# Which array half the next head's product uses, in the states loop and in the recurrence

## The chip, the cores and the metric

The kernel runs on the 8 cores of one Trainium2 chip. Each core computes 128 of the 1024 tokens of the output, and no core waits for another. The metric is the device time of the slowest core in microseconds (us). A profile is of one execution on that core. TensorE (PE in the profile) multiplies, with its weight loads on a row of their own (PEld); VectorE is DVE, ScalarE is ACT, GpSimd is POOL, and SP issues most DMAs.

## The reference, cut to what matters

The model is a Fourier mixer with a feed-forward block, then an RWKV-7 mixer with a feed-forward block, all in fp32. The change touches only the recurrence of the RWKV-7 mixer, which the reference writes as a scan over tokens, for 16 heads of 64 and two directions:

```python
def step(state, inp):
    r_t, w_t, k_t, v_t, a_t, b_t = inp
    sa = jnp.einsum('zbhij,zbhj->zbhi', state, a_t)
    state = (state * w_t[..., None, :]
             + sa[..., :, None] * b_t[..., None, :]
             + v_t[..., :, None] * k_t[..., None, :])
    y_t = jnp.einsum('zbhij,zbhj->zbhi', state, r_t)
    return state, y_t
```

## The kernel before

The scan is done in chunks of 64 tokens. Within a chunk the products of the decayed a, b, k, r with each other (Gram matrices of 64 x 64, masked to a triangle) give a unit triangular system; its 16 x 16 diagonal blocks are inverted by substitution on DVE, after a trip through DRAM that lays the blocks on partitions, and the rest of the system is solved by a short Neumann series of matrix products. Two heads share the 128 partitions: the even one has rows 0 to 63, the odd one rows 64 to 127. The list `half` holds these two slices. A product whose operands lie in rows `half[g]` and whose output lies in partitions `half[a]` of PSUM uses that row half and that column half of the array.

Stage one, `states` (from line 1326), finds the state that enters the core's own tokens. It runs over eight tiles of two heads (`each_tile`, `body(i, early, mid, late, linked)`), pipelined over iterations: `early` prepares the vectors of tile i+2, `mid` forms the L Gram of tile i+1, `late` does the rest of tile i, `linked` walks the chain over 14 chunk positions for tile i-1. `within` (line 2227) makes for one tile the transposes A and B and the Gram matrices R and L, each in two groups g = 0, 1 that fill the two banks of `pg`; for R and L, g is the head, so one group has one row half, and `c % 2` alternates the column half. ACT copies A and B out (`take`, line 1745), DVE masks R and L out (line 1960). `merge` (line 2245) makes the series M, Y0 to Y3 with `for h in half` inside, so both halves alternate, and then the operators O in four groups, of which each has one row half for the products AR x Y3 and both column halves; the K x I products (line 2282) then add to the same bank. DVE takes each group (`operator`). `link` (line 2286) multiplies one operator with the running state; ACT's `carry` puts the state back into SBUF for the next link. In PE's program one link stands between any two pieces of other work, and each link waits for the carry before it. The order on every engine is written out by hand in its `body`: on DVE V_A (a times the decays), mask R 0, V_B (b), mask R 1, V_K (k, the last operand of the tile), mask L 0 and 1, then the vectors of tile i+2 and the substitution; PE's L Gram waits for V_K, and so does ACT's `squares`.

Stage two, `recurrence` (line 2801), computes the outputs of the core's own two chunks for 16 pairs of direction and tile. PE forms for chunks 0 and 1 the Gram products (`gram`, 64 rows by all 128 columns, eight groups, first all of the even heads, then all of the odd ones) into two banks of `pg`, and the transposes (`turn`) into `py`. DVE masks each group with two multiplies. SP's `exchange` sends the blocks of the even heads after 8 of the 16 multiplies and those of the odd heads after 16, reads them back as `sub`, and after DVE's substitution writes the inverse and reads it into `DI` and `DIt` with 16 DMAs; for chunk 1 these also wait for the product U of chunk 0. DVE masks three groups of chunk 1 ahead of `substitute(0)` and five behind it, and runs `substitute(1)` ahead of the first add of the series. Then for each chunk PE runs `merge` and `advance`: the product M, X, three Neumann products U1 to U3, U, S (the new state) and y. `small` (line 2961) makes the products of one stage, eight in a row for one head parity and then eight for the other; X, S and y use all rows and one column half for eight in a row. All queues are in order: what stands behind a wait on an engine waits too.

## Time and profile before

| | us |
|---|---|
| median of three timed runs | 1997.23 (1995.05 to 2026.62) |
| profiled execution | 1971.44 |
| its span on the slowest core, core 0 | 1969.7 |
| other cores | 1955.6 to 1964.6 |
| PE busy | 1724.0 (88%) |
| DVE busy | 1025.2 (52%) |
| ACT busy | 647.2 (33%) |
| states loop, tiles, from about | 1271 to 1663 |
| recurrence, from about | 1671 to 1794 |

[...] An fp32 product is counted as two MATMUL instructions, a transpose as one. In a timeline the first number is the start in us from the start of the span and the second the time from the first start to the last end of the merged instructions; the bracket at the end is the idle time before them and what ended it.

### The profile page before, as it was taken

Reading aid. Unit: us, or ns where it says so; the run is one execution under the profiler, and the core shown is the slowest. Engines: PE = TensorE matmul, PEld = TensorE weight load, DVE = VectorE, ACT = ScalarE, POOL = GpSimd, SP = SyncE. Lnnn points to the kernel's source line nnn. Section 1 sums busy time; section 2 is a strip of 40 time slices with the busy share of each in tenths; the row PEclk is TensorE's granted clock in tenths of the full one; section 3 lists DMA queues with packets and bytes.
Section 4 is the critical chain, followed back from the end, with each engine's and each line's share of the span. In section 5 each row is a group of like instructions: output and inputs, shape, how many; then the busy total and the mean of one; then the engine's idle time right before and its main releaser. Section 6 shows DMA issues by size and latency. Waiting matters only on the chain. (4 is left out here: it accounts for less than half of the span.)

```text
span 1969.7 us, 30602 instructions; the slowest of 8 cores (1955.6 to 1969.7 us)
## 1 busy us (share of the span) xinstructions
PE 1724.0 (88%) x12913; PEld 1432.5 (73%) x12913; DVE 1025.2 (52%) x1577; ACT 647.2 (33%) x1053; POOL 395.0 (20%) x274
## 2 busy tenths in 40 slices
PE   2987999999999999997799866788888886896898
PEld 1776777888888888776578754667777774796897
DVE  6555253435343433437899705755545476534354
ACT  4224221212221222213456503344444552021243
POOL 2142323322432242210000245111111101200000
PEclk9898999999999999998899985777777785577899
DMA  6042102201220121023413234111111211205694
GB/s 193 22 141 64 43 22 65 65 29 36 65 64 8 57 64 54 11 87 86 129 28 101 67 126 125 40 30 35 35 34 35 45 22 39 38 13 149 215 303 151
DMA packets 207226, 144.49 MB, mean 73 GB/s; under 512 B 106367, under 2 KB 189439, under 8 KB 207090
## 3 DMA queue, kind: packets, MB, share of 16 engines
q1 hardware_dynamic: 201938, 125.36, 22.9%
q0 software_dynamic: 5152, 17.18, 3.1%
q8 instruction: 102, 1.67, 0.4%
q14 instruction: 34, 0.28, 0.1%
HBM read 123.05 MB, written 19.47 MB: 72 GB/s over the span
## 5 line engine op out<-in xcount | busy, mean ns | idle before, releaser
L109 PE MATMUL f_up<-l_x_hi,f_w_hi 128*128 128x512 f32 x704 | 281.5, 400 | 3.9 <-DVE f_t L902 3.9
L110 PE MATMUL f_up<-l_x_lo,f_w_hi 128*128 128x512 f32 x704 | 280.6, 399 | 0.0
L111 PE MATMUL f_up<-l_x_hi,f_w_lo 128*128 128x512 f32 x704 | 280.3, 398 | 0.0
L893 DVE TENSOR_TENSOR f_up<-f_up,everywhere 128x1024 f32<-128x1024 f32 x44 | 54.1, 1230 | 285.5 <-PE f_up L111 285.5
L109 PEld LDWEIGHTS f_up<-l_x_hi,f_w_hi 128*128 128x128 f32 x704 | 133.6, 190 | 36.8 <-issue 4.5
L111 PEld LDWEIGHTS f_up<-l_x_hi,f_w_lo 128*128 128x128 f32 x704 | 133.6, 190 | 32.6
L110 PEld LDWEIGHTS f_up<-l_x_lo,f_w_hi 128*128 128x128 f32 x704 | 133.7, 190 | 32.4 <-issue 0.2
L725 ACT ACTIVATE f_t<-f_up,l_taps 128x1024 f32<-128x1024 f32 x44 | 53.0, 1205 | 316.5 <-DVE f_up L893 316.5
L109 PE MATMUL f_dn<-f_a_hi,f_wo_hi 128*128 128x512 f32 x352 | 139.8, 397 | 15.5 <-DVE everywhere L916 8.7
L795 POOL TENSOR_TENSOR f_w_lo<-l_ff_w,f_w_hi 128x1024 fp32r<-128x1024 f32 x42 | 109.2, 2621 | 166.3 <-ACT f_w_hi L717 166.3
L110 PE MATMUL f_dn<-f_a_lo,f_wo_hi 128*128 128x512 f32 x352 | 138.9, 395 | 0.0
L111 PE MATMUL f_dn<-f_a_hi,f_wo_lo 128*128 128x512 f32 x352 | 138.6, 394 | 0.0
L916 DVE TENSOR_TENSOR everywhere<-f_dn,everywhere 128x512 f32<-128x512 f32 x176 | 114.6, 684 | 24.8 <-PE f_dn L111 24.0
L899 DVE SCALAR_TENSOR_TENSOR f_t<-f_up,l_taps,f_t 128x1023 f32<-128x1023 f32 x44 | 56.4, 1281 | 124.8 <-ACT f_t L725 124.0
L801 POOL TENSOR_TENSOR f_a_lo<-f_t,f_a_hi 128x1024 fp32r<-128x1024 f32 x20 | 47.8, 2405 | 319.4 <-ACT f_a_hi L735 319.4
L717 ACT CAST f_w_hi<-l_ff_w 128x1024 fp32r<-128x1024 f32 x42 | 43.9, 1049 | 160.7 <-DMA l_ff_w<-ffn_in 160.4
L109 PEld LDWEIGHTS f_dn<-f_a_hi,f_wo_hi 128*128 128x128 f32 x352 | 67.3, 191 | 32.5 <-DVE everywhere L916 10.9
L1771 ACT ACTIVATE st_SV<-st_pc,st_onward 64x64 f32<-64x64 f32 x208 | 63.9, 307 | 77.0 <-PE st_pc L2294 74.1
L2294 PE MATMUL st_pc<-st_SV,st_ops 128*64 128x64 f32 x448 | 45.3, 291 | 45.9 <-ACT st_SV L1771 23.4
L111 PEld LDWEIGHTS f_dn<-f_a_hi,f_wo_lo 128*128 128x128 f32 x352 | 67.1, 191 | 14.4
L110 PEld LDWEIGHTS f_dn<-f_a_lo,f_wo_hi 128*128 128x128 f32 x352 | 67.2, 191 | 14.1
L2294 PEld LDWEIGHTS st_pc<-st_SV,st_ops 128*64 128x64 f32 x448 | 28.3, 170 | 61.6 <-ACT st_SV L1771 26.5
(552 smaller groups left out, 3654.5 us busy)
## 6 DMA issues: line engine op xcount, KB each, us to landing
l_ff_w<-ffn_in SPq DMA_DIRECT2D x44, 512.0 KB, 6.3
everywhere<-ffn_in SPq DMA_DIRECT2D x16, 1024.0 KB, 14.1
f_wo<-ffn_out SPq DMA_DIRECT2D x11, 1024.0 KB, 5.5
l_ff_wo<-ffn_out SPq DMA_DIRECT2D x11, 1024.0 KB, 15.2
l_ff_w<-ffn_in SPq DMA_DIRECT2D x6, 1024.0 KB, 13.8
l_mix_w<-w_rkv SPq DMA_DIRECT2D x10, 512.0 KB, 3.8
fn_x<-fnet_fold SPq DMA_DIRECT2D x8, 512.0 KB, 5.1
fn_xr<-x_feat SPq DMA_DIRECT2D x8, 512.0 KB, 4.0
```

Of the source, the lines that this page charges most:

```text
L109: pe.matmul(out, whi, xhi, start=first, stop=False)
L110: pe.matmul(out, whi, xlo, start=False, stop=False)
L111: return pe.matmul(out, wlo, xhi, start=False, stop=last)
L717: act.copy(w_hi[u][i][:, :, :], w[i][:, :, :]).then_inc(s_whi, 1)
L725: act.activation(t[u][i][:, :].rearrange("p (a b) -> p a b", a=2), up[i][:, :, :], ACT.Identity, bias=c[:, bass.ds(k, 1), 3], scale=c[:, b ...
L795: pool.tensor_tensor(w_lo[u][i][:, :, :], w[i][:, :, :], f32(w_hi[u][i][:, :, :]), ALU.subtract).then_inc(s_wlo, 1)
L801: pool.tensor_tensor(a_lo[u][:, :], t[u][1][:, :], f32(a_hi[u][:, :]), ALU.subtract).then_inc(s_alo, 1)
L893: dve.tensor_tensor(flat, flat, rstd[:, :], ALU.mult).then_inc(s_scl, 1)
L899: dve.scalar_tensor_tensor(t[u][i][:, 1:S], flat[:, 0:S - 1], c[:, bass.ds(k, 1), 0], t[u][i][:, 1:S], ALU.mult, ALU.add).then_inc(s_conv, 1)
L916: dve.tensor_tensor(h[:, n, cc], dn[g % 4][:, :], h[:, n, cc], ALU.add).then_inc(s_add, 1)
L1771: act.activation(SV[q][half[hh], n + 1, hh, :], pc[half[hh], :], ACT.Copy, scale=onward[half[hh], t, n:n + 1]).then_inc(s["carry"], 1)
L2294: mm = pe.matmul(pc[half[hh], :], ops[q][:, n, hh, :], SV[q][:, n, hh, :], start=True, stop=True)
```

## The change

The change reorders products and moves some waits with them; what is computed is the same. In the diff, X and S (whose loops change as in `small`), the pairs of banks by name and ACT's order of the transposed copies are left out.

In the states loop, `within` keeps only the transposes. The new `triangles` makes R or L for both heads together, with the head as the inner loop, into both banks, and waits first until both banks are free. In `merge` the O groups become two pairs: the products of both heads alternate, and so do their K x I products. PE's program has a link after each half of A and of B instead of after each of A and B, then R whole, a link, L whole, a link. ACT's copies of A and B are cut in the same way, and `squares` moves behind the fourth carry.

In the recurrence, `gram` and `turn` work on four or eight heads of both parities at a time, in pairs of banks (`pg` and `pq`, `py` and `pm`). `small`, X, S, y and the `ask` products have the head parity as their inner loop. Both halves of SP's exchange wait for all 16 multiplies of the chunk. DVE masks four groups of chunk 1 ahead of the substitution instead of three. PE's `merge` also waits for all transposed copies.

```diff
--- before.py
+++ after.py
@@ -1742,13 +1742,12 @@
-                def take(kind, dst, i):
-                    for g in range(2):
-                        at = place[kind, i, g]
-                        act.wait_ge(s["gram"], at + 1)
-
-                        after(act, s["merge"], M_N * i)
-                        act.copy(dst[:, PAIRED[g]], pairs(pg[:, at % 2, 0:size(UNITS[g]), :])).then_inc(s["ga"], 1)
+                def take(kind, dst, i, g):
+                    at = place[kind, i, g]
+                    act.wait_ge(s["gram"], at + 1)
+                    after(act, s["merge"], M_N * i)
+                    act.copy(dst[:, PAIRED[g]], pairs(pg[:, at % 2, 0:size(UNITS[g]), :])).then_inc(s["ga"], 1)
@@ -1857,19 +1856,17 @@
                         act.wait_ge(s["vt_out"], 16)
-                    if late:
-                        take("A", slots(AR)[:, :, 0::3, :], i)
-                    steps(0)
-                    if late:
-                        take("B", pairs(BT[:, :, :]), i)
-                    steps(1)
+                    for n, (kind, dst) in enumerate((("A", slots(AR)[:, :, 0::3, :]), ("B", pairs(BT[:, :, :])))):
+                        for g in range(2):
+                            if late:
+                                take(kind, dst, i, g)
+                            steps(2 * n + g)
                     if early:
                         squares(t)
                         if t == 0:
                             act.wait_ge(s["rows"], 128)
                             act.copy(bias[:, :], raw_bias[:, :]).then_inc(s["set_a"], 1)
                             act.copy(rows[:, :], raw_rows[:, :]).then_inc(s["set_a"], 1)
-                    steps(2, 3)
                     if i == KT - 2:
@@ -2231,16 +2228,32 @@
                         pe.wait_ge(s[sem], value)
-                    for n in range(size(PAIRED[g]) if kind in "AB" else 0):
+                    for n in range(size(PAIRED[g])):
                         c = 2 * (PAIRED[g].start + n)
                         mm = pe.transpose(pg[:, at % 2, 2 * n:2 * n + 2, :].rearrange("p h t -> p (h t)"),
                                           x[:, "AB".index(kind), c:c + 2, :].rearrange("p c t -> p (c t)"), idn[:, :])
-                    for c in range(NPOS if kind in "LR" else 0):
-
-                        lhs, rhs = (1, 0) if kind == "L" else (0, 2)
-                        mm = pe.matmul(pg[half[c % 2], at % 2, c // 2, :], x[half[g], lhs, c, :], x[half[g], rhs, c, :],
-                                       start=True, stop=True)
                     mm.then_inc(s["gram"], 1)
+                def triangles(kind, t):
+                    x = abk[t % 2]
+                    pe.wait_ge(s["dve"], V_N * t + V_N)
+                    lhs, rhs = (1, 0) if kind == "L" else (0, 2)
+                    for g in range(2):
+                        at = place[kind, t, g]
+                        if at >= 2:
+                            sem, value = taken[fills[at - 2]]
+                            pe.wait_ge(s[sem], value)
+                    for c in range(NPOS):
+                        for g in range(2):
+                            at = place[kind, t, g]
+                            mm = pe.matmul(pg[half[c % 2], at % 2, c // 2, :], x[half[g], lhs, c, :], x[half[g], rhs, c, :],
+                                           start=True, stop=True)
+                            if c == NPOS - 1:
+                                mm.then_inc(s["gram"], 1)
@@ -2264,23 +2277,30 @@
                             pe.wait_ge(s["gd"], taken["R", t, 1][1])
+                        if kind == "O" and g % 2 == 0:
+                            continue
                         for n in range(size(UNITS[gg])):
                             j = UNITS[gg].start + n
                             if kind == "O":
-                                h = half[g % 2]
                                 for a in range(2):
-                                    pe.matmul(pm[half[a], at % 2, n, :], AR[h, j, a, :], Y3[h, j, :], start=n == 0, stop=False)
+                                    for odd, h in enumerate(half):
+                                        pe.matmul(pm[half[a], (at - 1 + odd) % 2, n, :], AR[h, j, a, :], Y3[h, j, :], start=n == 0,
+                                                  stop=False)
                                 continue
                             for h in half:
                                 mm = pe.matmul(pm[h, at % 2, n, :], factors[kind][0][h, j, :], factors[kind][1][h, j, :],
                                                start=True, stop=True)
                         for j in range(UNITS[gg].start, UNITS[gg].stop) if kind == "O" else ():
-
-                            hh, c = j % 2, j - j % 2 + g % 2
-                            mm = pe.matmul(pm[half[1 - hh], at % 2, j - UNITS[gg].start, :], x[:, 2, c, :], one[:, hh, :], start=False,
-                                           stop=j + 2 >= UNITS[gg].stop)
+                            for odd in range(2):
+                                hh, c = j % 2, j - j % 2 + odd
+                                mm = pe.matmul(pm[half[1 - hh], (at - 1 + odd) % 2, j - UNITS[gg].start, :], x[:, 2, c, :], one[:, hh, :],
+                                               start=False, stop=j + 2 >= UNITS[gg].stop)
+                                if not odd and j + 1 == UNITS[gg].stop:
+                                    mm.then_inc(s["merge"], 1)
                         mm.then_inc(s["merge"], 1)
@@ -2396,22 +2416,17 @@
                         pe.wait_ge(s["soft"], 2)
+                    for kind in "AB":
+                        for g in range(2):
+                            if late:
+                                within(kind, i, g)
+                            one_link()
                     if late:
-                        within("A", i, 0)
-                        within("A", i, 1)
+                        triangles("R", i)
                     one_link()
-                    if late:
-                        within("B", i, 0)
-                        within("B", i, 1)
+                    if mid:
+                        triangles("L", i + 1)
                     one_link()
-                    for g in range(2):
-                        if late:
-                            within("R", i, g)
-                        one_link()
-                    for g in range(2):
-                        if mid:
-                            within("L", i + 1, g)
-                        one_link()
                     if early:
...
@@ -2856,7 +2873,7 @@
                     for hh in range(2):
-                        sp.wait_ge(s["tri"], 16 * n + 8 + 8 * hh)
+                        sp.wait_ge(s["tri"], 16 * n + 16)
                         for k in range(NB):
@@ -2940,34 +2957,39 @@
                 def gram(n, q):
-                    for g in range(8):
-                        hh, j0 = g // 4, 4 * (g % 4)
-
-                        after(pe, s["tri"], 16 * n + 2 * g - 2)
+                    for u in range(4):
+                        bank = pairs_of_banks[u % 2]
+                        after(pe, s["tri"], 16 * n + 4 * u - 4)
                         for k in range(4):
-                            mm = pe.matmul(pg[:, g % 2, k, :], BK[q][half[hh], j0 + k, :, :],
-                                           G[q][half[hh], j0 + k, hh, :, :], start=True, stop=True)
-                        mm.then_inc(s["gram"], 1)
+                            for hh in range(2):
+                                mm = pe.matmul(bank[hh][:, k * P:(k + 1) * P], BK[q][half[hh], 4 * u + k, :, :],
+                                               G[q][half[hh], 4 * u + k, hh, :, :], start=True, stop=True)
+                                if k == 3:
+                                    mm.then_inc(s["gram"], 1)
                 def turn(n, q):
-                    for g in range(4):
-                        hh, j0 = g // 2, 8 * (g % 2)
-                        after(pe, s["bt"], 4 * n + g - 1)
+                    for u, bank in enumerate((py, pm)):
+                        after(pe, s["bt"], 4 * n + 2 * u - 2)
                         for k in range(8):
-                            mm = pe.transpose(py[:, g % 2, k, :],
-                                              BK[q][half[hh], j0 + k, :, :].rearrange("p f t -> p (f t)"),
-                                              idn[half[hh], half[hh]])
-                        mm.then_inc(s["tr"], 1)
+                            for hh in range(2):
+                                mm = pe.transpose(bank[:, hh, k, :],
+                                                  BK[q][half[hh], 8 * u + k, :, :].rearrange("p f t -> p (f t)"),
+                                                  idn[half[hh], half[hh]])
+                                if k == 7:
+                                    mm.then_inc(s["tr"], 1)
                 def small(out, lhs, rhs):
-                    for hh in range(2):
-                        for k in range(8):
+                    for k in range(8):
+                        for hh in range(2):
                             mm = pe.matmul(out(half[hh], k), lhs(half[hh], k), rhs(half[hh], k), start=True, stop=True)
                     return mm
                 def merge(n):
                     pe.wait_ge(s["ir"], 256 * n + 256)
                     pe.wait_ge(s["f"], n + 1)
+                    pe.wait_ge(s["bt"], 4 * NCH)
                     for g in range(2):
...
@@ -3008,11 +3030,12 @@
                         pe.wait_ge(s["bt"], 4 * NCH)
-                        for hh in range(2):
-                            for k in range(8):
-                                j = 8 * g + k
+                        for k in range(8):
+                            j = 8 * g + k
+                            for hh in range(2):
                                 pe.matmul(py[half[hh], g, k, :], SV[q][:, j, hh, :], G[q][:, j, hh, 1, :], start=True,
                                           stop=False)
+                            for hh in range(2):
                                 mm = pe.matmul(py[half[hh], g, k, :], UV[q][:, j, hh, :], LR[q][:, j, 1 + hh, :],
@@ -3023,8 +3046,8 @@
                 pe.wait_ge(s["tri"], 16 * NCH)
-                for h in half:
-                    for j in range(NP):
+                for j in range(NP):
+                    for h in half:
                         mm = pe.matmul(pg[h, 0, 0, j:j + 1], first[h, j, :], ask[h, j // KT, j % KT:j % KT + 1], start=True,
...
@@ -3085,12 +3108,13 @@
                     for g in some:
-                        hh, j0 = g // 4, 4 * (g % 4)
+                        hh, j0 = g % 2, 4 * (g // 2)
                         dve.wait_ge(s["gram"], 8 * n + g + 1)
+                        bank = pairs_of_banks[g // 2 % 2][hh]
                         for part, dst in ((other[hh], G[q][other[hh], j0:j0 + 4, hh, :, :]),
                                           (half[hh], LR[q][half[hh], j0:j0 + 4, 0:2 + hh:1 + hh, :])):
                             mk = mask[part, :, :].unsqueeze(1).to_broadcast([HD, 4, 2, CH])
-                            dve.tensor_tensor(dst, pg[part, g % 2, :, :].rearrange("p j (f t) -> p j f t", f=2), mk,
+                            dve.tensor_tensor(dst, bank[part, :].rearrange("p (j f t) -> p j f t", f=2, t=CH), mk,
                                               ALU.mult).then_inc(s["tri"], 1)
@@ -3127,11 +3151,11 @@
                 triangles(0, 0, range(8))
-                triangles(1, 1, range(3))
+                triangles(1, 1, range(4))
                 dve.wait_ge(s["mem"], MEM_DONE)
                 substitute(0)
-                triangles(1, 1, range(3, 8))
+                triangles(1, 1, range(4, 8))
                 substitute(1)
```

## Rows read from the trace of the kernel before

**Rows 1.** Table by stretches: us, each engine's busy time (instructions), PEclk, DMA share, GB/s.

```profile
1347.00:1367.00 20.00, 16.61 (x185) 13.41 (x187) 4.91 (x8) 10.18 (x23) 3.02 (x3) 0.51 0.25 42
...
1736.00:1757.00 21.00, 21.00 (x250) 20.88 (x249) 4.43 (x7) 2.57 (x5) 0.00 (x0) 0.51 0.10 18
1757.00:1794.00 37.00, 36.41 (x713) 36.00 (x711) 8.29 (x12) 11.64 (x20) 0.00 (x0) 1.00 0.05 6
```

**Rows 2.** Timeline of PE, one tile of the states loop: start, length, instructions, [wait <-releaser].

```profile
1322.58 1.85 PE L2277 MATMUL st_pm<-st_BT,st_DI 64*64 64x64 f32 x56
...
1336.10 1.15 PE L2274 MATMUL st_pm<-st_BT,st_AR 64*64 64x64 f32 x32 [0.23 <-DVE st_BT L1992]
1337.17 0.69 PE L2282 MATMUL st_pm<-st_one,st_abk 128*64 128x64 f32 x16
...
1342.17 0.98 PE L2236 MATMUL st_pg<-st_idn,l_early 128*128 128x128 f32 x7
1345.23 0.34 PE L2294 MATMUL st_pc<-st_SV,st_ops 128*64 128x64 f32 x4 [2.07 <-issue]
...
1348.88 1.76 PE L2241 MATMUL st_pg<-l_early 64*64 64x64 f32 x28
1354.03 0.48 PE L2294 MATMUL st_pc<-st_SV,st_ops 128*64 128x64 f32 x4 [3.39 <-ACT st_SV L1771]
...
1358.64 3.15 PE L2420 MATMUL st_pa<-st_head,st_once 128*128 128x2 f32 x14
```

**Rows 3.** Timeline of the other engines in the same tile.

```profile
1337.91 0.69 DVE L2002 TENSOR_TENSOR st_ops<-st_pm,st_one 128x512 f32<-128x512 f32 x1
1338.52 1.08 DVE L2022 TENSOR_TENSOR st_abk<-st_once 128x896 f32<-128x896 f32 x1
...
1346.27 0.97 ACT L1751 COPY st_BT<-st_pg 128x512 f32<-128x512 f32 x2
...
1350.74 0.63 DVE L1970 TENSOR_TENSOR st_AR<-st_pg,st_lower 128x448 f32<-128x448 f32 x1 [0.49 <-DVE st_abk L2030]
1351.29 1.08 DVE L2034 TENSOR_TENSOR st_abk<-st_once 128x896 f32<-128x896 f32 x1
```

**Rows 4.** Timeline of PE where the recurrence's gram products meet its transposes.

```profile
1684.86 0.42 PE L2948 MATMUL wkv_pg<-everywhere,l_early 64*128 64x128 f32 x1
1684.92 0.42 PE L2957 MATMUL wkv_py<-wkv_idn,l_early 64*128 64x64 f32 x2
1685.07 0.42 PE L2948 MATMUL wkv_pg<-everywhere,l_early 64*128 64x128 f32 x1
```

**Rows 5.** Timeline of PE through the recurrence.

```profile
1688.18 8.84 PE L2948 MATMUL wkv_pg<-everywhere,l_early 64*128 64x128 f32 x39
...
1714.09 6.26 PE L3028 MATMUL wkv_pg<-l_ask,l_first 64*64 64x1 f32 x61
...
1735.83 5.16 PE L2965 MATMUL wkv_pq<-wkv_U,wkv_M 64*64 64x64 f32 x61 [1.50 <-DVE wkv_U L3114]
...
1746.41 5.61 PE L2965 MATMUL wkv_pq<-wkv_U,wkv_DIt 64*64 64x64 f32 x61
...
1757.41 0.28 PE L3014 MATMUL wkv_py<-everywhere,wkv_SV 128*64 128x64 f32 x2
...
1764.20 3.40 PE L2965 MATMUL wkv_pm<-wkv_F,wkv_DI 64*64 64x64 f32 x64
```

**Rows 6.** Timeline of DVE and of SP's DMA issues in the recurrence.

```profile
1710.32 3.88 SPq L2880 DMA_DIRECT2D wkv_DIt<-scr_inverse_t  x8
...
1714.25 3.88 SPq L2862 DMA_DIRECT2D scr_blocks<-wkv_LR  x8
...
1723.37 0.16 DVE L3101 TENSOR_TENSOR wkv_prod<-wkv_inv,wkv_sub 128x1 f32<-128x1 f32 x1 [10.49 <-DMA wkv_sub<-scr_blocks]
...
1734.99 1.29 DVE L3114 TENSOR_TENSOR wkv_U<-wkv_pm,l_own 128x512 f32<-128x512 f32 x2
...
1755.90 5.39 SPq L2880 DMA_DIRECT2D wkv_DIt<-scr_inverse_t  x8
```

More of the change, by code:

```diff
@@ L2830, in recurrence @@
         py = b.ps("py", [P, 2, 8, CH])
+        pairs_of_banks = ([pg[:, n, :, :].rearrange("p k c -> p (k c)") for n in range(2)],
+                          [pq[:, n, :, :].rearrange("p k c -> p (k c)") for n in range(2)])
         names = ("mem", "in", "vt0", "vt1", "gram", "tri", "tr", "bt", "wr", "rd", "sub", "inv", "iw", "ir", "f", "pe_m", "m",
@@ L3000, in advance @@
                         pe.wait_ge(s["bt"], 4 * NCH)
-                        for hh in range(2):
-                            for k in range(8):
+                        for k in range(8):
+                            for hh in range(2):
                                 j = 8 * g + k
@@ L3010, in advance @@
                         pe.wait_ge(s["bt"], 4 * NCH)
-                        for hh in range(2):
-                            for k in range(8):
-                                j = 8 * g + k
+                        for k in range(8):
+                            j = 8 * g + k
+                            for hh in range(2):
                                 pe.matmul(py[half[hh], g, k, :], SV[q][:, j, hh, :], G[q][:, j, hh, 1, :], start=True,
                                           stop=False)
+                            for hh in range(2):
                                 mm = pe.matmul(py[half[hh], g, k, :], UV[q][:, j, hh, :], LR[q][:, j, 1 + hh, :],
@@ L3039, in turned @@
                     for g in range(4):
-                        hh, j0 = g // 2, 8 * (g % 2)
+                        hh, j0 = g % 2, 8 * (g // 2)
                         act.wait_ge(s["tr"], 4 * n + g + 1)
                         after(act, s["pe_s"], 2 * n - 2)
-                        act.copy(BT[q][:, j0:j0 + 8, hh, :], py[:, g % 2, :, :]).then_inc(s["bt"], 1)
+                        act.copy(BT[q][:, j0:j0 + 8, hh, :], (py, pm)[g // 2][:, hh, :, :]).then_inc(s["bt"], 1)
                 def merged(n):
```

## The prediction

> **What bounds the kernel now.** I read the table by stretches first [rows 1], then the TensorE timeline through one tile of the states loop [rows 2] with the other engines beside it [rows 3], then the first microseconds of the recurrence [rows 4], its TensorE work [rows 5] and the engine and the queue that wait on it [rows 6]. PE's busy share is no help: it is 88% of the whole run and 100% in stretches that run at half clock. [...] [rows 2] show the tile: a period of 49.6 us, mostly PE in order, with three waits that matter, 2.07 us at the first link (the operators must be out of PSUM), 3.39 us at the fourth, and almost nothing elsewhere. The tile is thus PE-bound with a serial chain PE, DVE, PE between the A transposes and the L Gram. In the recurrence PE is all that works for most of the time, in products of 64 columns.
>
> **What one product costs.** An fp32 product is two MATMUL instructions in these rows. Merges whose neighbours differ in both array halves take 1.85 us for 56 at full clock [rows 2], 33 ns each; the recurrence's, eight in a row in one 64x64 tile, 3.40 us for 64 [rows 5], 53 ns; at half clock these take 5.61 for 61, 92 ns. The states Gram, one row half with columns alternating, takes 1.76 us for 28 at half clock, 63 ns, and AR x Y3, likewise columns alone, 1.15 for 32 at full clock, 36 ns [rows 2]. So alternating columns alone already buys what the merges have. Whether two row halves run side by side when both use all columns is shown by a seam: gram products of the upper rows start at 1684.86 and 1685.07, 0.21 us apart, and between them, at 1684.92, two transposes of the lower rows [rows 4]; alone a gram instruction takes 8.84/39 = 0.23 us [rows 5]. They overlap fully, and work that is later in the program starts before work ahead of it.
>
> **Recurrence, the parts.** (a) *Gram and transposes.* 64 gram instructions a chunk at 0.23 us become 0.11 us. DVE's 16 mask multiplies of 0.7 us (11.4 us a chunk) become the bound, so chunk 0's masks end at about 1684.7 instead of 1687.1. The exchange now waits for all 16 and then issues 8 DMAs at 0.48 us, where four were already out: 1.9 us are given back. Substitution 0 starts 0.9 us earlier than its 1694.8, and its last results land in DI at about 1715.3. DVE's extra mask pair ahead of it falls into that wait. The mask multiplies left for chunk 1 end near 1709.5, and the 64 `ask` products, which ended at 1720.1 and cost 6.26 us [rows 5], end at 1713. The first merge starts at 1715.3 (bound by DMAs, of which the last was issued near 1713.8 [rows 6]) instead of 1720.1: 4.8 us. The new wait for the transposed copies costs nothing, they are out by 1700. (b) *Substitution 1.* SP's blocks for chunk 1 are queued behind the 16 returns [rows 6], so they go 0.9 us earlier; DVE's substitution ran from 1723.37 to 1734.99 with 2 us lost to a collision with GpSimd's F multiply, which now comes before it. It ends at 1731.9, and the second Neumann product starts at 1732.7 instead of 1735.83 [rows 5]: 3.1 us in all so far; PE idles some 6 us before, at half clock. (c) *Rest of chunk 0*, 28.4 us before. U2, U3, U, S are 64 instructions each and y is 128. At half clock, halved: 4 x 3.5 + 6.9 = 20.9 us; at full clock with the copies of UV (1.2 us a group) in the way, 12 us. I take two products at half clock and the rest at full, 15 us, so PE is done at about 1747.5. But merge 1 needs DI of chunk 1, whose 16 DMAs wait for U of chunk 0 and then take 9 us to issue and 1.9 to land [rows 6]: U at 1741, DI at 1751.7. That is a new wait of 4 us. Merge 1 starts at 1751.7, was 1764.20 [rows 5]: 12.5 us so far. (d) *Chunk 1*, 29.8 us at full clock before: six stages of 64 at 33 ns, 1.9 us each, S 2.5 (ACT's copies bind), y 4, in sum 18; after a wait of 4 us I add 3 for a stretch at half clock: 21 us, 8.8 less. That 128-row products halve as well rests on the K x I products of the states loop, 0.69 us for 16 with columns alternating [rows 2], 43 ns with their tail, against 58 ns in y (some 116 instructions from 1757.41 to 1764.20) [rows 5]. Recurrence: **21 us less**; bounds 10 (half clock throughout: chunk 1 takes 31) and 27 (full clock throughout, no wait).
>
> **States loop, the parts.** Only seven tiles have both Gram kinds. (e) *Operands.* O's four groups become two pairs. DVE took the first group at 1337.91 [rows 3]; the pair is ready at 38.9 if four products run at once, 39.8 if two. The K x I products change columns only at every second product, so they cost half as much again, 0.3 us a pair, counted in. DVE's order is fixed (operator, key x gate 1.08 us, operator, substitution, operators), all later by the same 1.0 us, and the first link waits for the last of them: 1346.2 for 1345.23. PE also waits near 1340 for DVE to free both banks; that is hidden in the wait for the link. (f) *A and B.* A's second half (0.45 us) was hidden in the link's wait and now follows it; ACT alternates copies (0.5 us [rows 3]) with carries (0.64 to 0.95), and each link waits for the carry before: the chain of four ends at 1350.4 where R had started at 1347.0. In return `squares`, which held the fourth link until 1354.03 [rows 2], is behind it. (g) *R and L.* R's two groups of 1.6 us become one of 56 instructions: 1.7 us if four products run at once (63 ns becomes half), 3.3 if not. Both masks then follow: 1352.2, with V_B (1.08) and V_K [rows 3] behind, V_K ends at 1355.6 (was 1352.4). L runs to 1357.4, a link, and the sum of squares starts at 1357.9 or, with a dearer O, 1358.4, where it started at 1358.64 [rows 2]. I take **0.5 us a tile, 3.5 us**. Nearest rows for four at once: columns pair up in the Gram's rows, row halves in the seam [rows 4]; no row has both. Bounds: 0.9 us a tile gained, 3.3 lost.
>
> **Sum.** 21.3 + 3.5 = 24.8 us off the profiled execution's 1971.4: 1946.6. The three timed runs have a median of 1997.2, 1.3% above it; I take off the same amount: **1972 us**, 1.2% less. Under 2% is about what a measurement of this kernel cannot tell from no change.
>
> **Rivals.** *Two at a time (ends slower).* If the two instructions of a product hold everything behind them, mixed tiles give 107 ns a product and no more: R and L keep 3.3 us, O's pair is ready at 39.8, the links start at 1347.2, V_K ends near 1358, the sum of squares begins at 1361.9, 3.3 us late in each of seven tiles, 23 us, and the last tile pays 3 more for R and O. It decides as soon as the loss passes 3 us a tile. Against a recurrence gain of 21 the kernel is 5 us slower: 2002 us. For it: no row shows more than two instructions under way in the array. Against it: the order broken at the seam [rows 4]. [...] *The clock helps the states loop.* Denser products shorten the 20 us at half clock [rows 1] by 4, which is 2 us a tile and 14 in all: 1958 us; against it, the longer waits at 1340 and 1346 come just where the clock fell. *The change does not do what it says:* row halves with all columns do not overlap in steady work (the seam has three products only), gram stays PE-bound, the first merge gains 1 us of `ask` alone; the Neumann products still gain: 1977 us.
>
> **How the numbers follow.** Forecast 0.50, two at a time 0.17, clock down 0.12, clock up 0.12, no overlap 0.05, something else 0.04. The range reaches from 1950 (the clock rival with the upper bound of the recurrence) to 2003 (the slower rival). Beyond 2% faster (under 1957) needs the clock rival or both upper bounds: 0.16. Beyond 2% slower (over 2037) needs more than any case prices: 0.05. Within: 0.79.
>
> **What would show it.** Gram of the recurrence: 0.11 us an instruction and DVE without gaps until about 1685. Merge 0 five microseconds earlier, bound by DI. U2 after DVE's substitution, at about 1732.7. A wait of some 4 us before merge 1 that ends on a DMA. Chunk 1's stages near 2 us each. In the states tile: R's 56 in 1.7 us (3.3 would be the slower rival), the 3.39 us wait gone, a wait of 3 to 4 us before L that ends on V_K, the first link 1 us later against the O products. I would be wrong altogether if alternating neighbours kept 53 ns in the recurrence.

## The result, and the profile after

Over 21 executions each, the changed kernel has a median of 1968.45 us and the kernel before 1984.58 (all executions counted). The ratio is 0.9914, with a 95% interval from 0.9888 to 0.994: a gain of 17 us, 12 to 22. The forecast had taken 24.8 us off a median of 1997.23. That the time came out within 4 us of the 1972 is luck: the gain was 8 us smaller than forecast, and the kernel before, timed again beside it, was itself 13 us faster. The ratio and the times and counts of the experiments leave out executions in which one die showed a lower clock than usual (in one of them 0.77 to 0.79 on cores 4 to 7 against 0.89 to 0.90 on the others), which is why some kernels have few.

The profiled execution took 1957.13 us, its span on the slowest core (6) is 1955.4, and the other cores' spans go down to 1937.6. PE's busy time fell from 1724.0 to 1653.9 us, and that of VectorE, ScalarE and GpSimd stayed within 5 us. These are the lines of the page that answer to the table of before:

```profile
span 1955.4 us, 30604 instructions; the slowest of 8 cores (1937.6 to 1955.4 us)
PE 1653.9 (85%) x12913; PEld 1359.2 (70%) x12913; DVE 1021.0 (52%) x1577; ACT 648.1 (33%) x1053; POOL 393.2 (20%) x274
```

The slowest core is another one than before, so stages are compared as means over the eight cores. "States" runs from the start of the first Y3 merge to the last product of the states loop, "recurrence" from its first product to its last; both, the time ahead of them and the time behind are read off the TensorE timelines of all cores. Some 8 us between the two stages belong to neither. Hardly anything of the edits lies ahead of the first Y3 merge, and yet that column varies from 1277.6 to 1284.5, so stages are compared and not spans. The six kernels below the empty line are experiments.

| us, mean of 8 cores | before states | states | recurrence | behind | span |
|---|---|---|---|---|---|
| kernel before | 1279.9 | 380.5 | 117.0 | 175.5 | 1960.6 |
| changed kernel | 1280.8 | 383.8 | 98.1 | 176.1 | 1946.6 |
| | | | | | |
| only the recurrence changed | 1279.6 | 380.5 | 98.3 | 174.4 | 1940.4 |
| the same, 64-row stages serial | 1280.5 | 380.1 | 117.0 | 175.3 | 1960.6 |
| only the states loop changed | 1277.6 | 383.6 | 119.4 | 176.3 | 1964.5 |
| all but O | 1283.7 | 366.4 | 99.0 | 174.6 | 1931.4 |
| recurrence and O | 1281.4 | 390.2 | 98.0 | 175.7 | 1953.0 |
| all but O, an inverse for each chunk | 1281.8 | 367.0 | 93.3 | 176.1 | 1925.9 |

**The recurrence** gave 18.9 us, and the states loop took 3.3 back. By core the changed recurrence takes 97.2 to 99.4 us. The changed states loop takes 377.4 to 388.6, where before it took 379.8 to 383.0 on every core, so its 3.3 us are a mean of cores that range from 3 us under that of before to 8 over it. First the recurrence in TensorE's timeline of core 0 (start, length, instructions, the wait ahead with what ended it), to be read against [rows 5]:

```profile
1677.26 2.08 PE L2967 MATMUL wkv_pg<-everywhere,l_early 64*128 64x128 f32 x16 [1.15 <-DVE wkv_LR L3117]
1679.90 2.08 PE L2967 MATMUL wkv_pq<-everywhere,l_early 64*128 64x128 f32 x16 [0.57 <-DVE wkv_LR L3117]
...
1707.23 3.58 PE L3051 MATMUL wkv_pg<-l_ask,l_first 64*64 64x1 f32 x64 [12.57 <-DVE wkv_LR L3117]
1714.27 3.68 PE L2986 MATMUL wkv_pm<-wkv_F,wkv_DI 64*64 64x64 f32 x64 [3.47 <-issue]
...
1730.68 3.68 PE L2986 MATMUL wkv_pq<-wkv_U,wkv_M 64*64 64x64 f32 x64 [8.07 <-DVE wkv_U L3138]
1734.12 3.08 PE L2986 MATMUL wkv_pm<-wkv_U,wkv_M 64*64 64x64 f32 x64
...
1750.57 3.37 PE L2986 MATMUL wkv_pm<-wkv_F,wkv_DI 64*64 64x64 f32 x64 [5.08 <-DMA wkv_DIt<-scr_inverse_t]
1753.88 2.08 PE L3006 MATMUL wkv_pq<-wkv_SV,everywhere 128*64 128x64 f32 x64
1755.89 2.08 PE L2986 MATMUL wkv_pm<-l_own,wkv_M 64*64 64x64 f32 x64
...
1764.39 2.36 PE L3026 MATMUL wkv_pq<-wkv_UV,wkv_BT 128*64 128x64 f32 x64 [0.34 <-ACT wkv_UV L3085]
```

The gram products take 2.08/16 = 0.13 us an instruction with their tail, starting 0.11 apart, and now wait for DVE's masks; `ask` takes 56 ns an instruction where it took 103 (the gram products shown and `ask` ran at the lower clock, 0.50, in both kernels). A stage of 64 takes 2.08 us at the full clock, 1.00 (33 ns), where it took 3.40. Merge 0 starts 41.9 us after the first gram product (48.9 in [rows 5]'s run). PE waits 8.07 us for DVE's second substitution and 5.08 us for the inverse of chunk 1. The table by stretches (length, busy times of PE, PEld, DVE, ACT and POOL, granted clock as a share, which in these tables lies between 0.50 and 1.00, DMA share, GB/s), from S of chunk 0 to merge 1 and for chunk 1:

```profile
1739.40:1750.60 11.20, 6.06 (x194) 5.79 (x194) 2.68 (x4) 4.78 (x8) 0.00 (x0) 0.97 0.27 26
1750.50:1771.50 21.00, 19.73 (x576) 18.89 (x576) 6.83 (x10) 8.30 (x14) 0.00 (x0) 0.93 0.01 3
```

**The states loop.** The same tile as [rows 2, 3], all engines:

```profile
1330.62 1.90 PE L2294 MATMUL st_pm<-st_mid 64*64 64x64 f32 x56
1331.96 0.68 DVE L1989 TENSOR_TENSOR st_BT<-st_pm,st_mid 128x512 f32<-128x512 f32 x1
1333.20 0.55 DVE L1989 TENSOR_TENSOR st_BT<-st_pm,st_mid 128x384 f32<-128x384 f32 x1
1334.11 1.16 PE L2290 MATMUL st_pm<-st_BT,st_AR 64*64 64x64 f32 x64 [1.60 <-DVE st_BT L1989]
1335.20 1.20 PE L2300 MATMUL st_pm<-st_one,st_abk 128*64 128x64 f32 x32
1336.40 0.69 DVE L1999 TENSOR_TENSOR st_ops<-st_pm,st_one 128x512 f32<-128x512 f32 x1 [1.94 <-PE st_pm L2300]
1339.18 0.93 PE L2290 MATMUL st_pm<-st_BT,st_AR 64*64 64x64 f32 x48 [2.77 <-DVE st_ops L1999]
...
1343.73 0.48 PE L2314 MATMUL st_pc<-st_SV,st_ops 128*64 128x64 f32 x4 [1.32 <-issue]
...
1348.61 1.77 PE L2253 MATMUL st_pg<-l_early 64*64 64x64 f32 x56 [0.25 <-ACT st_BT L1750]
1353.81 1.58 PE L2253 MATMUL st_pg<-st_abk 64*64 64x64 f32 x56 [3.02 <-DVE st_abk L2031]
...
1355.83 3.15 PE L2435 MATMUL st_pa<-st_head,st_once 128*128 128x2 f32 x14
```

The first row is the Y3 merge; in the kernel before it began at 1333.96:

```profile
1333.96 1.90 PE L2277 MATMUL st_pm<-st_mid 64*64 64x64 f32 x56
```

R and L take 1.77 and 1.58 us for 56 instructions, the pair of O 1.16 us for 64. But O begins 3.49 us after Y3's start instead of 2.14, because the pair fills both banks of `pm` and the second one holds Y3's second half until DVE has taken it (the row at 1333.20). The first operator comes at 5.78 us (before 3.95), the first link at 13.11 (before 11.27), the sum of squares at 25.2 (before 24.7).

O starts 3.5 us after Y3 in each of the seven tiles and on cores 0, 1, 2, 5 and 6 alike. What differs between the cores is the clock. Between 1290 and 1650 us the two cores of 377 and 378 us (1 and 2) spent 135 and 145 us at the lower clock, the two of 388.5 us (5 and 6) 174 to 179, and in the kernel before all cores 166 to 172.

### The profile page after: what moved, and what is told of

Read it like the earlier page. It is cut to its first block and busy times, and to the rows that moved or that the text cites. A ratio compares the mean times of both kernels' runs of the same rounds, so it can differ in the third digit from the quotient of the medians.

```text
span 1955.4 us, 30604 instructions; the slowest of 8 cores (1937.6 to 1955.4 us)
## 1 busy us (share of the span) xinstructions
PE 1653.9 (85%) x12913; PEld 1359.2 (70%) x12913; DVE 1021.0 (52%) x1577; ACT 648.1 (33%) x1053; POOL 393.2 (20%) x274
## 5 line engine op out<-in xcount | busy, mean ns | idle before, releaser
L899 DVE SCALAR_TENSOR_TENSOR f_t<-f_up,l_taps,f_t 128x1023 f32<-128x1023 f32 x44 | 56.4, 1281 | 119.4 <-ACT f_t L725 118.5
L110 PEld LDWEIGHTS f_dn<-f_a_lo,f_wo_hi 128*128 128x128 f32 x352 | 67.2, 191 | 14.1
L109 PE MATMUL mp_ps<-mp_x_hi,l_x_hi 128*128 128x512 f32 x128 | 52.0, 406 | 16.8 <-DVE mp_x_lo L1228 12.9
## 6 DMA issues: line engine op xcount, KB each, us to landing
everywhere<-ffn_in SPq DMA_DIRECT2D x16, 1024.0 KB, 11.6
```

The costliest lines, as they stand in the source:

```text
L109: pe.matmul(out, whi, xhi, start=first, stop=False)
L110: pe.matmul(out, whi, xlo, start=False, stop=False)
L899: dve.scalar_tensor_tensor(t[u][i][:, 1:S], flat[:, 0:S - 1], c[:, bass.ds(k, 1), 0], t[u][i][:, 1:S], ALU.mult, ALU.add).then_inc(s_conv, 1)
```

## The experiments

Main theory: the recurrence gives all of the gain. In the states loop the new R and L with their moved links gain too, and the O pair costs more than that, by its bank. Rivals: the states loop is neutral, or its loss is a matter of the moved links; and in the recurrence, that the earlier exchange rather than the denser stages is what pays.

**The two stages apart.** Edits: the functions of one stage as in the changed kernel, those of the other as before. Only the recurrence changed:

> The recurrence as changed, the states loop as before. My theory: the recurrence takes 98 us instead of 117 (mean of the cores), and the states loop's part of the change costs some 4 us net, so this kernel is about 19 us faster than before and 3 to 4 us faster than the whole change. Rival: the two parts help each other through the clock, and alone the recurrence gains less than 15 us.

Four runs, median 1951.5 (the kernel before, beside it, 1973.3), ratio 0.989 [0.986, 0.992]: recurrence 98.3 us, states 380.5 as before. Only the states loop changed:

> The states loop as changed, the recurrence as before. My theory: from the first Y3 product to the loop's end 383 us instead of 380 (mean of the cores), so the kernel is slower by 0 to 6 us, because O's first pair waits 1.6 us for the second half of Y3. Rival: the loss in the trace is chance of the clock's steps, and the loop alone is as fast as before or faster.

Two runs, 1971.86 and 1980.04, too few for a ratio against 1973.3. The trace has states 383.6 and recurrence 119.4 (112.2 to 121.8 by core; 112.3 to 122.2 before). So the whole gain lies in the recurrence, and a mean loss of 3 us in the states loop comes without it too. The rival of this run is right in part: by core the loop took 377.5 to 388.6 us, three cores at about 378 with 139 to 145 us at the lower clock and three at about 388 with 176 to 180. How much a single core wins or loses goes with its clock; the mean over eight cores has come out 3 us longer twice.

**O's pair out, the rest in.**

```diff
-    (pair) for a in range(2): for odd, h in enumerate(half):
-               pe.matmul(pm[half[a], (at - 1 + odd) % 2, n, :], AR[h, j, a, :], Y3[h, j, :], ...)
+    (group g) h = half[g % 2]; for a in range(2):
+               pe.matmul(pm[half[a], at % 2, n, :], AR[h, j, a, :], Y3[h, j, :], ...)
```

> The whole change, but O's four groups as before, each of one row half. My theory: the first link comes 1.8 us earlier against Y3 than with the pairs, so each of seven tiles ends 1.5 us earlier than before the change, and the kernel is 26 to 30 us faster than before, 8 to 12 faster than the whole change. Rival: the chain of A, B and the links is what costs time; then this kernel is within 3 us of the whole change.

Two runs, 1942.47 and 1942.43, 31 us under the 1973.3 beside them where 26 to 30 were expected. The states loop falls to 366.4 us, 14.1 under the kernel before and 17.4 under the changed one. The same place in its tile:

```profile
1328.46 1.90 PE L2290 MATMUL st_pm<-st_mid 64*64 64x64 f32 x56
...
1330.59 1.15 PE L2287 MATMUL st_pm<-st_BT,st_AR 64*64 64x64 f32 x32 [0.23 <-DVE st_BT L1989]
1331.66 0.69 PE L2295 MATMUL st_pm<-st_one,st_abk 128*64 128x64 f32 x16
1332.40 0.69 DVE L1999 TENSOR_TENSOR st_ops<-st_pm,st_one 128x512 f32<-128x512 f32 x1
...
1339.72 0.34 PE L2307 MATMUL st_pc<-st_SV,st_ops 128*64 128x64 f32 x4 [2.41 <-issue]
...
1344.28 1.77 PE L2253 MATMUL st_pg<-l_early 64*64 64x64 f32 x56 [0.25 <-ACT st_BT L1750]
```

One head's group needs one bank: O starts 2.13 us after Y3, the first operator at 3.94, the link at 11.26, as before. The same kernel, timed again:

> The whole change but with O's four groups as before, timed in rounds against the kernel before. By its traced states loop, 366.4 us in the mean of the cores against 380.5 before and 383.8 with the whole change, and its recurrence of 99.0 against 117.0, it should stand 29 to 32 us below the kernel before (ratio 0.983 to 0.987) and 14 to 17 below the whole change. If the gain of its states loop belonged to that one profiled execution, the ratio comes out at 0.990 or above, as with the recurrence alone.

Three runs, median 1941.8, ratio 0.9823 [0.9793, 0.9853] against 1974.09; states 367.0 (366.1 to 368.7 by core), recurrence 98.6. The gain is not that of one execution.

**O's pair in, R, L and the links as before.**

> The recurrence as changed, in the states loop only O in pairs. My theory: O's pairs put the first link 1.8 us later and nothing gives it back, so the loop takes 10 to 14 us longer than before and the kernel is 5 to 9 us faster than before. Rival (cost in the A, B and link order): the loop takes as long as before, the kernel is 19 us faster.

Nine runs, median 1964.9, ratio 0.996 [0.9943, 0.9977]. States 390.2 us, 9.7 above the kernel with only the recurrence changed; 10 to 14 were expected. The pair costs 9.7 us alone and 17.4 with the new Gram beside it.

**The same pair without the bank.** Its first pair goes into the banks of `pg`, which are free there, and A waits for operator 1 instead:

```diff
+    o_bank = pg if kind == "O" and gg == 0 else pm
-    pe.matmul(pm[half[a], (at - 1 + odd) % 2, n, :], AR[h, j, a, :], Y3[h, j, :], ...)
+    pe.matmul(o_bank[half[a], (at - 1 + odd) % 2, n, :], AR[h, j, a, :], Y3[h, j, :], ...)
```

> The whole change, but O's first pair goes into the two banks of pg, which are free then, so that neither pair waits for a bank (the second still needs the second half of Y3 as its operand). My theory (the pairs cost time because they wait for banks): the first link comes 0.5 us later than with four groups instead of 1.8, the states loop takes 370 us against 384 with the whole change and 366 with four groups. Rival (a pair costs because both its groups are ready late, whatever the banks): 378 us or more.

Three runs, median 1948.0, ratio 0.9832 [0.9731, 0.9933]. States 376.1 us, between the 370 of the theory and the 378 of the rival:

```profile
1327.91 1.90 PE L2300 MATMUL st_pm<-st_mid 64*64 64x64 f32 x56
...
1330.20 1.16 PE L2296 MATMUL st_pg<-st_BT,st_AR 64*64 64x64 f32 x64 [0.39 <-DVE st_BT L1989]
...
1332.56 0.93 PE L2296 MATMUL st_pm<-st_BT,st_AR 64*64 64x64 f32 x48
1332.62 0.69 DVE L1999 TENSOR_TENSOR st_ops<-st_pg,st_one 128x512 f32<-128x512 f32 x1 [0.85 <-PE st_pg L2306]
...
1339.89 0.48 PE L2320 MATMUL st_pc<-st_SV,st_ops 128*64 128x64 f32 x4 [4.08 <-issue]
```

O now starts 2.29 us after Y3 and the second pair follows without a wait: 7.7 of the 17.4 us come back, so the bank is shown to cost that much; that it costs all of the 17.4 is not shown. The first operator is still 0.77 us later than in groups of one head (4.71 against 3.94), since DVE waits for both heads' products, and the link 0.7. PE, done early, waits 4.08 us at the link, and from 1290 to 1650 us the cores are at the lower clock for 182 us on average, against 158 with the groups of one head. The remaining 9.7 us come with these two; whether they are all of it, and how it divides between them, no run separates.

**The links.** As O's groups of one head, but with one link behind all of A and one behind all of B, two behind R and two behind L, and the squares ahead of the third carry, as in the kernel before:

> O in four groups, R and L whole for both heads, but A and B each followed by one link as before the change, and ACT's squares ahead of the third carry. My theory: products four at a time are worth 14 us only together with the moved links; here the fourth link waits again for squares (3 us), and the states loop takes 374 to 380 us against 366 for o_before. Rival: the moved links are worth nothing, 366.

Two runs, median 1945.7, ratio 0.9828 [0.9727, 0.993]. States 375.0 us: of the 14.1 us that the loop gains without the O pair, 8.6 come from the moved links (with the moved squares) and 5.5 from R and L as one. The wait that the prediction had seen in [rows 2] at the fourth link is back:

```profile
1337.62 1.77 PE L2254 MATMUL st_pg<-l_early 64*64 64x64 f32 x56 [0.81 <-ACT st_BT L1750]
1339.32 0.48 PE L2308 MATMUL st_pc<-st_SV,st_ops 128*64 128x64 f32 x4
...
1344.43 0.48 PE L2308 MATMUL st_pc<-st_SV,st_ops 128*64 128x64 f32 x4 [4.63 <-ACT st_SV L1770]
1344.84 1.77 PE L2254 MATMUL st_pg<-st_abk 64*64 64x64 f32 x56
```

**What four tiles of the array give.** As O's groups of one head, but R and L go through the even positions and then the odd ones. The row half still alternates at every product, the column half stays for 14:

```diff
-    for c in range(NPOS):
+    for c in (*range(0, NPOS, 2), *range(1, NPOS, 2)):
```

> As o_before, but R and L run through the even positions first and then the odd ones, so that the row half alternates while the column half stays for 14 products. My theory (four 64x64 tiles at work at once make 31 ns an instruction at half clock): with two tiles at work an instruction takes 55 to 63 ns, R's 56 take 3.3 us instead of 1.77, and the states loop is 10 us longer. Rival (the row half alone decides): 31 ns as in o_before.

One run, 1972.32; states 384.0 us. The same R as at 1344.28 above:

```profile
1351.53 2.89 PE L2253 MATMUL st_pg<-l_early 64*64 64x64 f32 x56 [0.25 <-ACT st_BT L1750]
```

52 ns an instruction against 32 (1.77/56), both at a granted clock of 0.50. Alternating rows alone is not enough; it is the four tiles in turn that give 32 ns. Of the forecasts, R's 2.89 us is under the 3.3, and the loop lost more than the 10. The 1.1 us here, and 0.6 in L (2.36 us for 1.77), make 12 us over seven tiles, two thirds of the 17.6 lost. The rest was not taken apart; by core this loop took 375.2 to 388.4 us, where that of the kernel above took 362.8 to 367.7.

**Is it the exchange or the stages?** Only the recurrence changed, and of it only gram and transposes: `small`, X, S, y and `ask` take eight products of one half again.

```diff
-    for k in range(8):
-        for hh in range(2):
+    for hh in range(2):
+        for k in range(8):
             mm = pe.matmul(out(half[hh], k), lhs(half[hh], k), rhs(half[hh], k), start=True, stop=True)
```

> The states loop as before, and in the recurrence the gram products and transposes alternate as in the change, but the 64-row stages (merge, X, the four U stages, S, y, ask) go through 8 products of one half and then 8 of the other again. Theory (stages): the overlap is to be had in every stage. The 64-product stages should take 5.2 to 5.9 us at the half clock (81 to 92 ns an instruction) and 3.4 us at the full one (53 ns) instead of 3.6 and 2.1. The time before the inverse stays as with the change, since only gram and transposes lie there; five stages from X to U, S and y and merge stand on the path of either chunk, so the recurrence, 98.3 us in the mean of the cores with only it changed, becomes 106 to 115. Rival (gram): what was won is the earlier start of the exchange of blocks, and the stages were hidden by the DMAs or by VectorE's eviction; then it stays within 98 to 102.

One run, 1971.33; recurrence 117.0 us, just what it was before. That is outside the 106 to 115 of the theory that the stages matter, on the side away from the rival. What the traces show for it is the clock. On core 3, from U2 to merge 1 (us, busy times, the granted clock third from the end), first the kernel before, then the serial stages, then the changed kernel, each with its U2:

```profile
1730.51:1750.69 20.18, 19.50 (x385) 19.29 (x385) 5.98 (x9) 5.95 (x10) 0.00 (x0) 1.00 0.19 28
1730.51 3.20 PE L2965 MATMUL wkv_pq<-wkv_U,wkv_M 64*64 64x64 f32 x61 [0.53 <-DVE wkv_U L3114]
```

```profile
1737.70:1765.27 27.57, 27.57 (x385) 27.38 (x385) 5.98 (x9) 5.37 (x9) 0.00 (x0) 0.66 0.14 21
1737.70 5.63 PE L2971 MATMUL wkv_pq<-wkv_U,wkv_M 64*64 64x64 f32 x61 [4.04 <-DVE wkv_U L3122]
```

```profile
1730.94:1750.23 19.29, 14.47 (x384) 14.05 (x384) 5.90 (x9) 5.96 (x10) 0.00 (x0) 0.85 0.20 30
1730.94 3.68 PE L2986 MATMUL wkv_pq<-wkv_U,wkv_M 64*64 64x64 f32 x64 [8.18 <-DVE wkv_U L3138]
```

Before, four cores (1, 2, 3, 6) did this stretch at full clock (1.00) in 20 us, behind a wait for DVE of 0.31 to 0.53 us, and four, core 0 among them, in 27 to 28 us at 0.64 to 0.68, behind one of 0.91 to 1.50. With serial stages U2 comes 3.2 to 4.7 us earlier after the first gram product (on core 3, 60.3 for 63.5), but behind a wait of 3.5 to 4.0 us, and all eight cores run the stretch at 0.63 to 0.66. So the earlier exchange is worth 4 us on a core such as 0, whose clock was down anyway, and costs 4 on a core such as 3; the mean is nil (merge 1 at 87.75 us after the first gram product in both). Nil is not exact: in the run with only the states loop changed, which has the recurrence of the kernel before, six cores had the clock down and the mean recurrence was 119.4 us. With alternating stages the wait is twice as long and the clock still 0.85: a stage at the lower clock costs 3.7 us instead of 5.6, and the clock comes back during the next (on core 0 the stage behind U2 takes 3.08 us at 0.61 and the one after it 2.20 at 1.00). So with the earlier exchange the stages bring all of the 18.7 us; what they would bring without it no run shows, and none holds the clock while it moves the exchange.

**The wait for chunk 1's inverse.** As O's groups of one head, with DI and DIt of chunk 1 in buffers of their own, so that SP's reads do not wait for U of chunk 0:

```diff
-    after(sp, s["pe_u"], 2 * n)
-    for dst, src in ((DI, "inverse"), (DIt, "inverse_t")):
+    for dst, src in ((DI[q], "inverse"), (DIt[q], "inverse_t")):
```

> O in four groups, and DI and DIt of their own for the recurrence's second chunk, so that its 16 DMAs wait no more for U of the first. My theory: the wait of 5 us before merge 1 goes, y of chunk 0 is followed at once by merge 1, the recurrence takes 93 to 94 us instead of 99, the kernel is 5 us faster than o_before. Rival: the blocks then land no earlier, or the DMAs and DVE get in each other's way, and less than 2 us is won.

Three runs, median 1940.2, ratio 0.9797 [0.9699, 0.9895]. Merge 1 has no wait ahead and runs at 1.00:

```profile
1728.44 2.08 PE L2978 MATMUL wkv_pm<-wkv_F,wkv_DI 64*64 64x64 f32 x64
1730.45 2.09 PE L2998 MATMUL wkv_pq<-wkv_SV,everywhere 128*64 128x64 f32 x64
```

The recurrence falls from 99.0 to 93.3 us, as expected, which shows that wait to have cost 5.7 us, some 1.5 of it in the slower merge (3.63 us in the timed run of the kernel above, 2.08 here). Timed again:

> The same with the two chunks' inverses in buffers of their own, timed in more rounds beside the kernel above. The recurrence was 93.3 us against 99.0, the rest the same: 5 to 6 us below the kernel above and 34 to 38 below the kernel before (ratio 0.980 to 0.984). If the earlier merge of chunk 1 only moves the wait to what comes after the recurrence, the two come out equal.

Three runs, median 1938.4, ratio 0.9796 [0.976, 0.9832]; recurrence 92.7. It beats both kernels: 35.7 us under the kernel before, where the change as made gained 17. Against the one that keeps its reads behind U it is 3.4 us faster by the medians, where 5 to 6 were expected; the intervals overlap, so between these two the traces decide and not the times.

## Why the prediction held, and where it did not

In short: the recurrence was forecast to gain 21.3 us and gained 18.9 in the mean of the cores; the states loop was forecast to gain 3.5 and lost 3.3. The one step that failed in kind is (e).

**(a), gram and the first merge: right in kind, the gain half as large again.** Gram came at 0.11 us, DVE was the bound, the reads of the blocks were issued at 1690.16 and the first merge came 7.0 us earlier after the first gram product, instead of 4.8. The exchange lost less than assumed: I had let 2.7 us pass from the last block's issue to the read's, and it took 1.24. The other 0.7 us of the surplus is in the masks, done 12.8 us after the first gram product where I had 13.5.

**(b), the second substitution: right in kind, the gain twice as large:** U2 58.4 us after the first gram product instead of 64.7; 3.1 were forecast and 6.3 came. The blocks of chunk 1 went 2.5 us earlier instead of 0.9, and again only 1.24 us passed from the last block's issue to the read's (2.74 before), 1.5 more. The collision was priced right: before, a multiply of 0.27 us had taken 2.34 while GpSimd's of 2.35 us ran beside it; now GpSimd's runs from 1718.13 to 1720.49 and only the first multiply of the substitution, 0.42 us for 0.16, still meets it. The substitution took 9.8 us where it had taken 11.6. **(c), merge 1,** was to be 12.5 us earlier and was 14.8 on core 0 (78.25 for 93.04), behind a wait of 5.08 us that ended on a DMA, as described. **(d), chunk 1: right,** 20.3 us for 21 (before it took 29.2, where I had read 29.8). The 3 us for a stretch at half clock behind the wait were an estimate of mine; merge 1, behind 5.08 us, ran at 0.57 and took 3.37 us, and the stages X to U ran at 1.00 in 2.08 each. In sum 23.6 us less on core 0, where 21 were forecast. The mean over the cores is only 18.9: [rows 5] are of a core whose clock was down in chunk 0, and four others had it up, on which the recurrence had taken 112 to 113 us and not 122. I had read one core's clock as the kernel's.

**(e), the operands: this step failed.** The first link was to come 1.0 us later against the Y3 merge; it came 1.84 later. The K x I products were priced too high (0.3 us more a pair than before; they took 1.20 us for 32, 38 ns each against 43), and the O products as forecast. What was left out is the bank: [rows 2] show O's first group behind a wait of 0.23 us for one bank of Y3, and I did not ask what a pair that fills two banks would wait for. That wait is 1.60 us. Of the second pair's I had said that it hides in the wait for the link; it is 2.77 us, and the link's own fell from 2.07 to 1.32.

**(f), the links: right in kind, short by a little.** The chain from first link to R took 4.88 us instead of 4.2, and transposes and links ran at the lower clock (0.50; before, 1.00 from the first link to R). The squares no longer hold a link. **(g), R and L: right,** 56 instructions in 1.77 us, and a wait of 3.02 us before L that ends on V_K. For the tile shown, the sum of squares came 0.5 us later after Y3 instead of 0.5 earlier, and the loop 3.3 us longer instead of 3.5 shorter. The net hid two large terms: (f) and (g) were given 1.5 us a tile, 10.5 in all, and brought 14.1; (e) was given a loss of 1.0 a tile, 7 in all, and cost 9.7 alone and 17.4 beside the others.

**The rivals.** Two products at a time falls: R took 1.77 us, not 3.3, and the four tiles gave 32 ns an instruction where two gave 52, both at 0.50. At the seam [rows 4], the sign against it beforehand, the transposes of 1684.92 start ahead of the gram product of 1685.07, which the program has before them. I had given 0.12 to a clock that stays down through the whole recurrence, as it was before in its first chunk (0.51 from 1736 to 1757 us in [rows 1]), which left 10 us of gain there and 3.5 in the states loop, 1984 us. That was half true: chunk 1 ran at 0.93, but the clock is what ate the exchange's gain. That a denser PE lifts the clock in the states loop fell as a gain in the mean: the time at the lower clock went from 169.5 to 159.8 us between 1290 and 1650, but the loop was 3.3 us longer. On cores 1 and 2, with 135 and 145 us, it did happen, for 3 us in all and not 14. That nothing overlaps in gram fell with its 0.11 us.

## What to carry to other kernels

Before merging two groups that take turns in a pair of buffers into one that fills the pair, ask what is still in the second buffer: here the moved links and the denser R and L paid 14 us, and the pair took 17, of which 7.7 came back when its first half went to banks that were free. Small products on TensorE paid most when four tiles took turns (32 ns an instruction at the lower clock), then when row half and column half changed together (57), and least in one tile (92). But denser products are worth only what their consumer lets through: R and L brought 5.5 us, O's pair, just as dense, lost 9.7. And when a change makes PE wait longer, price the stretch behind the wait at the clock it will have, on every core: with waits of 3.5 to 4.0 us all eight cores ran the stretch behind at 0.63 to 0.66, and an exchange some 4 us earlier was worth nothing in the mean of eight cores. Before a stage is called faster or slower, look at all cores: the same program gave 377 and 389 us on two of them.

## What the runs showed of the hardware

On core 0 of the kernel before, the recurrence's 64 gram products are 128 MATMUL instructions and its 64 transposes 64. The times that follow are per MATMUL instruction, for products of 64 x 64 on 64 columns. At a granted clock of 1.00: 53 ns all in one tile (3.40 us for 64) [rows 5], 33 with both halves changing (1.85 us for 56) [rows 2], 36 with only the columns changing (1.15 us for 32) [rows 2], 18 with four tiles in turn (1.16 us for 64). At 0.50: 92 in one tile (5.61 us for 61) [rows 5], 63 with columns alternating (1.76 us for 28) [rows 2], 52 with rows alternating and columns held for 14 (2.89 us for 56), 57 with both changing together (3.68 us for 64), 32 with four tiles (1.77 us for 56). Products of 64 rows on all 128 columns in alternating row halves start 0.11 us apart (16 in 2.08 us, each 0.42 long), where alone they took 0.23 (8.84 us for 39) [rows 5], both at 0.50. I had not expected the clock to differ between cores that run the same program at the same point: 1.00 on four, behind waits of 0.31 to 0.53 us, and 0.64 to 0.68 on four, behind waits of 0.91 to 1.50.
